# Hybrid attention and state-space layer on 8 cores: a new order for the early loads, the weight rotation and the tail

### What is the reference?

```python
proj = x @ w_in                                   # (8, 2048, 2048) @ (2048, 10280)
q, k, v, f_logit, z_att, z_ssd, xbc, dt_raw = jnp.split(proj, ...)
att = fox_attention(q, k, v, log_sigmoid(f_logit + b_forget))   # 8 heads of 128, causal
att = att * silu(z_att)
xbc = silu(causal_depthwise_conv(xbc, conv_w, conv_b))
dt = softplus(dt_raw + dt_bias)
y = ssd_chunked(xs, dt, A, Bm, Cm) + d_skip * xs  # 32 heads of 64, 8 groups, chunks of 128
y = gated_group_rmsnorm(y, z_ssd, ssd_norm_w)
h = concatenate([att, y]) @ w_out                 # (2048, 3072) @ (3072, 2048)
out = layer_norm(2 ** 0.25 * x + h, ln_g, ln_b)
```

### Which lines change?

- The first piece of x (0,0) and the weights of `fdt` are loaded as f32 through SyncE's queue, into buffers that are used later (`GBC`, and `ROWB` with `DEC`), and ScalarE and VectorE cast them.
- The ring of slots goes round plainly, 0 to 12. `fdt` and `tab` of the last quarter are computed in step 2, not step 3, and the last quarter of x is loaded after `k` of step 1, not step 2. Of head 1's weights, three pieces are loaded after that table, six with the units of step 3, one at its end; before, six came with the units and four at the end.
- Eleven blocks of `w_out` are loaded one by one behind single units of steps 29 to 31, into x pieces 1 to 11, each waiting for a unit's result (`KT`, `QT`, `GZ`).
- The table of the square root is loaded after tile 13's statistics; the last tile's final passes and stores go in three pieces of 1024, 704 and 320 columns, not four of 512.

```diff
-    queue = list(range(10)) + [0, 1, 2, 3, 4, 5, 6, 10, 11, 12, 7, 8, 9]
-    while len(queue) < 83:
-        queue.append(queue[-13])
+    queue = [n % 13 for n in range(83)]
...
+    sf = at(GBC_OFF, [128, 1024], F32, "sf")
+    sx = at(ROWB_OFF, [128, 2048], F32, "sx")
...
+    DMA("sp", [(sf[:, :], wpack[:, 0:1024])], "sf", [], sfb, -3000, 1 << 19)
+    for h in range(2):
+        DMA("sp", [(sx[:, h * 1024:(h + 1) * 1024], xT[0, 0, :, h * 1024:(h + 1) * 1024])], "sx%d" % h, [],
+            [b_sx[h]] + (sxb if h == 0 else []), -2999 + h, 1 << 19)
+    for h in range(2):
+        e = ("act", "dve")[h]
+        CPY(e, fdtw[:, h * 512:(h + 1) * 512], sf[:, h * 512:(h + 1) * 512], 512, sfb, [b_fdt[h]], -500)
+    for n in range(4):
+        e = ("act", "dve")[n % 2]
+        CPY(e, xq[0][:, n, :], sx[:, n * 512:(n + 1) * 512], 512, [b_sx[n // 2]] + sxb, [b_x00[n]], -499 + n)
-    stream = ["fdt", (0, 0), (0, 1), "k", (0, 2), (0, 3), "xs0", "q", "xs1", (1, 0), (1, 1), (1, 2), (1, 3), "B", "C",
+    stream = [(0, 1), "k", (0, 2), (0, 3), "xs0", "q", "xs1", (1, 0), (1, 1), (1, 2), (1, 3), "B", "C",
...
+    def wo_load(n, prio, gate):
+        k = n - 2
+        home = at(xoff + k * 4096, [128, 2048], BF16, "wo")
+        late_home[n] = (home, b_xq[k // 4][k % 4])
+        DMA("pool", [(home[:, :], w_out[n])], "wo%d" % n, [], [b_xq[k // 4][k % 4]], prio, 1 << 20, after=gate)
...
-            if i == 0:
-                kinds = ["fdt"] + kinds[:4] + ["tab"] + kinds[4:]
+            if s == 2:
+                kinds = ["fdt", "k", "xs0", "q", "xs1", "tab", "fdt3", "tok0", "B", "tok1", "C", "tok2", "tab3", "tok3"]
...
+                if kind in ("fdt3", "tab3"):
+                    do_unit(kind[:3], s, i, 3, t)
...
+                if kind == "tab3":
+                    for n in (0, 1, 2):
+                        slab_load((KORD[n], 1), t + n)
                 if s == 2 and kind in ("k", "xs0", "q", "xs1"):
-                    x_load(3, ("k", "xs0", "q", "xs1").index(kind), t, [KT[2][1]])
-                if s == 3 and kind in FM:
-                    slab_load((kind, 1), t)
-                elif q == 3 and 0 < i < 7 and kind in FM:
+                    x_load(3, ("k", "xs0", "q", "xs1").index(kind), t, [KT[1][1]])
+                if q == 3 and i < 7 and kind in FM:
                     slab_load((KORD[KORD.index(kind) + 3], i + 1), t + 3)
...
+                if s > 28:
+                    r = s % 2
+                    gates = {"k": KT[s % 5][1], "q": QT[r][1], "tok0": GZ[r][1], "tok1": GZ[r][1]}
+                    if kind in gates:
+                        n = 3 + 4 * (q - 1) + ("k", "q", "tok0", "tok1").index(kind) - 1
+                        if n >= 3:
+                            wo_load(n, t + 3, [gates[kind]])
             T[0] += 4.5
-            if s == 3:
-                for n in (6, 7, 8, 9):
-                    slab_load((KORD[n], 1), T[0])
-            elif q == 3 and i < 7:
+            if q == 3 and i < 7:
                 slab_load((KORD[9], i + 1), T[0])
...
-    for n in range(1, 12):
-        homes.append((at(xoff + n * 4096, [128, 2048], BF16, "wo"), b_xq[n // 4][n % 4], start[28 + n // 4] + n % 4))
+    for n in range(3, 14):
+        homes.append(late_home[n] + (0.0,))
...
-    ACT(mv[:, 0, 3:4], cc("prm", 4, 5), AF.Sqrt, 1, [b_cst], [b_mv[0]], base + 12 * TILE, bias=cc("prm", 4, 5), nptr=1)
...
-            bq = [Buf("rq%d" % j) for j in range(4)]
-            for j in range(4):
-                js = slice(j * 512, (j + 1) * 512)
+            bq = [Buf("rq%d" % j) for j in range(3)]
+            for j, (ca, cb_) in enumerate(((0, 1024), (1024, 1728), (1728, 2048))):
+                js = slice(ca, cb_)
...
+        if t == 13:
+            ACT(mv[:, 0, 3:4], cc("prm", 4, 5), AF.Sqrt, 1, [b_cst, b_st[1]], [b_mv[0]], tb + 22, bias=cc("prm", 4, 5), nptr=1)
```

More of the change, by code:

```diff
@@ L469, in build_program @@
     HAL = [(alloc([128, 4], F32, "hal"), Buf("hal%d" % i)) for i in range(4)]
+    ROWB_OFF = cur[0]
     ROWB = ring(3, [128, 512], F32, "rowb")
     DEC = ring(2, [128, 512], BF16, "dec")
+    assert cur[0] - ROWB_OFF == 8192
     CB = ring(2, [128, 128], BF16, "cb")
@@ L480, in build_program @@
     NW = ring(1, [128, 256], F32, "normw")
+    GBC_OFF = cur[0]
     GBC = ring(2, [128, 512], F32, "gbc")
@@ L507, in build_program @@
     fdtw = alloc([128, 1024], BF16, "fdtw")
-    b_fdt = Buf("fdt")
+    b_fdt = [Buf("fdt%d" % h) for h in range(2)]
+    b_sx = [Buf("sx%d" % h) for h in range(2)]
+    b_x00 = [Buf("x00_%d" % n) for n in range(4)]
     tokt = alloc([128, 4, 128], F32, "tokt")
@@ L518, in build_program @@
     late_bufs += b_tab
-    pro_bufs = b_pt + [b_tokt, b_tmp2, b_rst, b_fdt, b_idn]
+    pro_bufs = b_pt + b_fdt + [b_tokt, b_tmp2, b_rst, b_idn]
     assert cur[0] - poff >= 3 * 4096
@@ L604, in DMA @@
                     after=after)
-    DMA("sp", [(cst[:, :], cpack[:, 0:200])], "cst", [], [b_cst], 0, 102400)
+    DMA("sp", [(cst[:, :], cpack[:, 0:200])], "cst", [], [b_cst], -2000, 102400)
     KORD = ("k", "xs0", "q", "xs1", "B", "C", "tok0", "tok1", "tok2", "tok3")
-    queue = list(range(10)) + [0, 1, 2, 3, 4, 5, 6, 10, 11, 12, 7, 8, 9]
-    while len(queue) < 83:
-        queue.append(queue[-13])
+    queue = [n % 13 for n in range(83)]
     def slot_of(kind, i):
@@ L620, in slab_load @@
     def slab_load(name, prio, gate=()):
[L621 to L628, removed]
+        s = slot_of(*name)
+        o = woffs[name]
+        DMA("pool", [(slots[s][:, :], wpack[:, o:o + 2048])], "slot%d" % s, list(gate), [b_slot[s]], prio,
+            1 << 20, 300.0 if prio < -990 or name[1] > 1 else 230.0, after=pro_bufs if s >= NSLOT else ())
+        where[name] = s
     def x_load(q, j, prio, gate=()):
@@ L632, in x_load @@
             "xq%d_%d" % (q, j), list(gate), [b_xq[q][j]], prio, 1 << 20, 300.0 if q < 2 else 230.0)
-    stream = ["fdt", (0, 0), (0, 1), "k", (0, 2), (0, 3), "xs0", "q", "xs1", (1, 0), (1, 1), (1, 2), (1, 3), "B", "C",
+    sf = at(GBC_OFF, [128, 1024], F32, "sf")
+    sx = at(ROWB_OFF, [128, 2048], F32, "sx")
+    sfb = [b for _, b in GBC]
+    sxb = [b for _, b in ROWB + DEC]
+    DMA("sp", [(sf[:, :], wpack[:, 0:1024])], "sf", [], sfb, -3000, 1 << 19)
[9 more added lines that the diff above has]
+    stream = [(0, 1), "k", (0, 2), (0, 3), "xs0", "q", "xs1", (1, 0), (1, 1), (1, 2), (1, 3), "B", "C",
               "tok0", "tok1", "tok2", "tok3", (2, 0), (2, 1), (2, 2), (2, 3)]
     for n, it in enumerate(stream):
-        if it == "fdt":
-            slab_load(it, n - 1000)
-        elif isinstance(it, tuple):
+        if isinstance(it, tuple):
             x_load(it[0], it[1], n - 1000)
@@ L642, in build_program @@
             slab_load((it, 0), n - 1000)
-    DMA("sp", [(idn[:, :], cpack[:, 200:456])], "idn", [b_xq[0][0]], [b_idn], 0, 131072)
-    DMA("sp", [(rst[:, :], cpack[0:64, coffs["rst"][0]:coffs["rst"][0] + 512])], "rst", [b_xq[0][0]], [b_rst], 0, 131072)
+    DMA("sp", [(idn[:, :], cpack[:, 200:456])], "idn", [b_x00[3]], [b_idn], 0, 131072)
+    DMA("sp", [(rst[:, :], cpack[0:64, coffs["rst"][0]:coffs["rst"][0] + 512])], "rst", [b_x00[3]], [b_rst], 0, 131072)
     CPY("dve", idb[:, :], idn[:, 0:128], 128, [b_idn], [b_idb], 0)
@@ L676, in copies, with xpiece @@
         return (slice(0, 1), [1, 128, 512], b_row1[q]) if i < 2 else (slice(0, 16), [16, 8, 512], b_row[q])
+    def xpiece(q, j):
+        return b_x00 if (q, j) == (0, 0) else [b_xq[q][j]]
     def unit_fm(name, q, m, t, first=False):
@@ L685, in unit_fm @@
         else:
-            W, sl, bs = 128, slots[where[name]], b_slot[where[name]]
+            W, sl, bs = 128, slots[where[name]], [b_slot[where[name]]]
         sv = sl[:, :].rearrange("p (k w) -> p k w", w=W)
@@ L690, in unit_fm @@
                   j == 3 and k == 3, 512, False) for k in range(4)],
-                [bs, b_xq[q][j]], [bkb[bk]], 1e6 + t + 0.2 * j)
+                bs + xpiece(q, j), [bkb[bk]], 1e6 + t + 0.2 * j)
         return bk
@@ L701, in unit_tok @@
                   j == 3 and k == 3, 512, False) for k in range(4)],
-                [b_slot[s], b_xq[q][j]], [bkb[bk]], 1e6 + t + 0.2 * j)
+                [b_slot[s]] + xpiece(q, j), [bkb[bk]], 1e6 + t + 0.2 * j)
         return bk
@@ L1040, in build_program @@
         do_unit(kind, q, 0, q, due() if kind != "tab" else T[0])
+    late_home = {}
+    def wo_load(n, prio, gate):
[3 more added lines that the diff above has]
+        DMA("pool", [(home[:, :], w_out[n])], "wo%d" % n, [], [b_xq[k // 4][k % 4]], prio, 1 << 20, after=gate)
     for s in range(32):
@@ L1050, in build_program @@
             for kind in kinds:
-                t = due() if kind != "tab" else T[0]
-                do_unit(kind, s, i, q, t)
+                t = T[0] if kind in ("tab", "tab3") else due()
+                if kind in ("fdt3", "tab3"):
+                    do_unit(kind[:3], s, i, 3, t)
+                else:
+                    do_unit(kind, s, i, q, t)
+                if kind == "tab3":
```

(24 more changed lines are left out.)

### Where does the old version spend its time?

One profiled execution on the slowest core, in us unless ns is written; L12 is line 12 of the kernel. 1 busy time (PEld: TensorE's weight loads), 2 busy tenths in 40 slices (PEclk: granted clock), 3 DMA queues, 4 the chain that ended last, 5 costly groups with the idle time before them and its releaser, 6 DMA issues.

```text
span 1688.6 us, 31896 instructions; the slowest of 8 cores (1676.4 to 1688.6 us)
## 1 busy us (share of the span) xinstructions
PE 1642.1 (97%) x9108; PEld 803.3 (48%) x9108; DVE 1130.3 (67%) x2341; ACT 852.0 (50%) x1977; POOL 875.5 (52%) x1379
## 2 busy tenths in 40 slices
PE   6999799999999999999999999999999999999997
PEld 2454354455455455455554454455444544444443
DVE  2577577676876877688767876876767766444444
ACT  2767566565666567666656666666666610000000
POOL 3266455564765677467646755665656523222221
PEclk9999899999999999999999999999999999999999
DMA  9965856785458345644662464239564676444431
GB/s 152 153 88 84 142 69 85 97 120 105 110 98 145 76 95 103 119 89 90 124 84 75 90 119 78 59 77 148 124 120 98 193 199 191 137 137 137 138 94 75
DMA packets 180538, 190.55 MB, mean 113 GB/s; under 512 B 118828, under 2 KB 137004, under 8 KB 175980
## 3 DMA queue, kind: packets, MB, share of 16 engines
q1 hardware_dynamic: 164060, 125.32, 32.9%
q0 software_dynamic: 16304, 63.18, 24.1%
HBM read 198.74 MB, written 39.85 MB: 141 GB/s over the span
## 4 chain that ended last, share of the span: by engine, by line
PE 91%; DMA 6%; DVE 1%; issue 1%; ACT 1%; POOL 0%; DVEq 0%; SPq 0%; ACTq 0%; POOLq 0%
PE bank L539 91%; DMA xq<-xT 2%; DMA mixd<-yn 1%; DMA rowb<-arowd 1%; DMA slab<-wpack 1%; DVE acc L572 0%; POOL xq L600 0%; DVE xt L572 0%; ACT L550 0%; PE bank L815 0%; POOL slab L600 0%; ACT ptmp L550 0%; ACT acc L550 0%; DVE BT L572 0%; POOL t L561 0%
## 5 line engine op out<-in xcount | busy, mean ns | idle before, releaser
L539 PE MATMUL bank<-xq,slab 128*128 128x512 bf16 x3072 | 729.6, 381 | 3.2 <-DMA slab<-wpack 2.3
L539 PE MATMUL bank<-slab,xq 128*128 128x512 bf16 x2048 | 483.5, 380 | 0.0
L539 PEld LDWEIGHTS bank<-xq,slab 128*128 128x128 bf16 x3072 | 294.8, 98 | 315.5 <-issue 12.7
L572 DVE SCALAR_TENSOR_TENSOR acc<-u,cst,acc 128x512 f32<-128x512 f32 x384 | 323.2, 844 | 85.2 <-ACT acc L550 58.0
L539 PEld LDWEIGHTS bank<-slab,xq 128*128 128x128 bf16 x2048 | 197.4, 98 | 208.8 <-issue 1.9
L550 ACT ACTIVATE dec<-rowb,nb 128x128 bf16<-128x128 f32 x512 | 202.8, 397 | 32.6 <-PE bank L539 21.7
L550 ACT ACT_TABLE_LOAD x16 | 20.5, 1283 | 317.4 <-DVE mv L1155 310.6
L550 ACT ACTIVATE P<-bank,boff 128x512 bf16<-128x512 f32 x192 | 131.2, 684 | 76.1 <-PE bank L539 74.5
L539 PE MATMUL bank<-wo,mTa 128*128 128x512 bf16 x704 | 163.7, 379 | 0.0
L572 DVE SCALAR_TENSOR_TENSOR xt<-xt,bank 128x512 f32<-128x512 f32 x64 | 43.9, 686 | 141.2 <-PE bank L539 140.9
L561 POOL TENSOR_TENSOR xdd<-xtok,dtde 128x256 bf16<-128x256 bf16 x120 | 85.6, 714 | 86.5 <-PE bank L539 65.5
(11 more groups left out here) (109 smaller groups left out, 2190.5 us busy)
## 6 DMA issues: line engine op xcount, KB each, us to landing
slab<-wpack POOLq DMA_DIRECT2D x80, 512.0 KB, 8.5
rowb<-arowd SPq DMA_DIRECT2D x128, 256.0 KB, 4.4
xt<-x_tok SPq DMA_DIRECT2D x16, 1024.0 KB, 5.0
out<-xt SPq DMA_DIRECT2D x15, 1024.0 KB, 3.9
xq<-xT POOLq DMA_DIRECT2D x16, 512.0 KB, 25.7
gbc<-growd SPq DMA_DIRECT2D x32, 256.0 KB, 4.8
mixd<-yn SPq DMA_DIRECT2D x128, 64.0 KB, 2.4
wo<-w_out POOLq DMA_DIRECT2D x11, 512.0 KB, 9.6
```

Of the source, the lines that this page charges most:

```text
L539: fns.append(lambda e, o=o, a=a, b=b, s=s, t=t: e.matmul(o, a, b, start=s, stop=t))
L572: return p.op("dve", [lambda e: e.scalar_tensor_tensor(out=o, in0=a, scalar=s, in1=b, op0=op0, op1=op1)], dve_us(n, nptr) + (0.12 if nptr ...
```

### How fast was the old version?

| | before |
|---|---|
| time, median of 3 runs | 1692.46 us |
| the profiled execution's own time | 1690.16 us |
| its span (slowest core, core 0) | 1688.6 us |
| spans of the eight cores | 1676.4 to 1688.6 us |
| mean granted TensorE clock, by core | 0.993 to 0.996 |
| TensorE busy | 1642.1 us, 97% |
| VectorE, ScalarE, GpSimd busy | 1130.3, 852.0, 875.5 us |
| DMA, mean | 113 GB/s, 190.55 MB |
| chain that ended last | 91% matmuls, 6% DMA |

### Did it help?

The edit saved 0.69% of the run time.

The changed kernel takes 1682.04 us against 1693.15 us for the kernel before, medians of 20 runs each. The ratio is 0.9931 with a 95% interval of 0.9917 to 0.9945: 0.69% faster, or 11.7 us of 1693.15.

A forecast was written before the change was run, and what follows sets the result against it. TensorE was taken to bound the kernel, with 1642.1 of 1688.6 us in matmuls. Terms 1 + 9 + 2.5 + 1.7 = 14.2 us, cut to 13.5 us off 1692.5, gave 1679 us, range 1671 to 1689.

The forecast's parts named there:

- the stall near 200 us: TensorE's 8.6 us wait for VectorE's oa plus 2.9 us at low clock; 9 of 11.5 us expected back.
- The head: Start of the kernel: same bytes over a second queue begin earlier, two casts cost part; 1 us gained.
- The waits for qT and cb: Two TensorE waits of 3.8 us behind transfers, the first where several output blocks are fetched together; 2.5 us gained.
- The tail: Last tile: table load of 1.28 us leaves chain, fewer VectorE passes 0.3 us, smaller store; 1.7 us.
- The strongest counter: Near 90 us: last x quarter needed earlier, row loads wait, 15 us stall, old one stays; 1703 us, slower 0.08.

### Why was the prediction right in size and wrong in its reasons?

The time, 1682.04 us, lies 3 us above the 1679 us that were forecast, within the range. The terms of the sum:

**The main cause: the stall near 200 us.** It was right that this stall, 8.6 us and a clock of 0.70 behind it, was the prize. Counted by work done (the columns of a core's matmuls added up in order; what a matmul starts later than the work before it explains is lost), the slowest core of the kernel before loses 14.1 us between 125 and 208 us of work and that of the changed one 1.3; as medians of three other cores it is 11.1 and 1.3. Forecast were 9 us. The step that failed is the reason: "the last four weight pieces of head 1 are issued in one burst", and spreading them frees the small transfers. In the trace of before only six pieces had been issued when TensorE stopped at 191.7 us; the next two followed at 197.2 us. The DMA engines are as busy in the changed kernel in that stretch, 0.96 to 1.01, as before, 0.94 to 1.02 on seven of the eight cores. With the early table, the rotation and the load times undone the kernel took 1671.2 us against 1671.8 us with them (both with plain transfers in place of transposing ones, as all figures of experiments here), and the stall stayed away.

What replaces it is the order. The list scheduler makes a new order of every engine's instructions and issues from any change, and in more than one of these orders the stall does not come. The head of the change by itself (the first piece of x and the weights of `fdt` as f32 through SyncE's queue, with copies) brings 1680.4 us to 1673.1 us, 7.3 of the 8.6 us that the whole change brings there (by the ratios to the full kernel on each chip 6.6 of 9.6 us). The rest of the change without the head removes the stall as well, but took 1681.1 us, because its order has another one: a store of 22.5 us near 350 us, and TensorE 10.3 us idle behind it. It is not less traffic either: with the head alone 6.57 MB were moved between 170 and 215 us, against 6.74 MB before.

How the order does it has two sides, and the runs do not part them. In the order of before, VectorE's yn pass (it writes the normalised state-space rows and needs a buffer that an earlier store holds), which waited 11.2 us for a store of 23.4 us, stands directly ahead of the oa pass (attention's sum, read out of the bank that TensorE needs next); in the order with the head, oa comes first, and on GpSimd the border of u, the convolution's input, ahead of a pass on a late row load. But the store also landed sooner there, after 12.6 to 14.7 us against 13.9 to 22.8, so that yn did not wait at all, while the row loads took no less than before, 14.8 us against 12.1 in the median. And 2.1 of the 9.1 us that the kernel with the head is ahead at 208 us of work were won before 62 us. That order matters is shown by moving passes alone: with the yn pass moved, the wait for oa vanished and one of 7.2 us for cb, a copy that VectorE makes behind the convolution, came some 25 us later, 1680.9 us; with GpSimd's pass moved as well that one vanished too and 2.0 to 4.3 us for dec, the decay block made from a row load, remained, 1680.4 us. The two moves recovered a third of the loss in that stretch and none of the time. So it stays open how much of the gain is the places of these passes and how much the earlier landing; an order of before with the loads of the new head, or the reverse, was not run.

By the Trainium skill, page "TensorE: Matmul & The Clock Gate", section "Architectural detail: the array is 16× 32×32, not 1× 128×128", VectorE's and GpSimd's queues are strictly first in, first out; the rows of yn ahead of oa agree: VectorE stood idle for 11.2 us up to 199.4 us, and the last matmul that oa needs had ended at 188.8 us. By the Trainium skill, page "DMA: Bandwidth & Descriptors", section "Anatomy of one DMA — SWDGE (gpsimd) path", a lone transfer takes about 2 us and its bytes at 436 GB/s, an estimate of 2.2 us for the 64 KB store if its queue behaved alike; here it took 23.4 us behind three row loads of its queue and beside the weight pieces, and the one 5.4 us ahead of it 3.8 us, so the measurement decides.

**The head.** Forecast: 1 us gained by an earlier start. Measured: the first matmul at 14.3 us, not 10.5, since it now waits for the second half of the f32 piece and its copy, and 0.6 to 0.9 us behind after 8 to 25 us of work. The sign was wrong there. In the kernels with plain transfers this is made good soon, with 21.9 us lost against 24.0 at 62 us of work; in the full pair the cores spread too widely at that mark (22.4 to 26.5 us after) to tell. As a change of order it is the largest term.

**The waits for qT and cb, 2.5 us.** They are gone in the trace after, and the term was too small: on the slowest core of before the lag grew by 11.8 us between 1042 and 1500 us of work, where the wait for qT of 3.8 us lies, and on every core of after with a complete trace by 7.2, so 4.6 us there alone. It is not shown to be the doing of the blocks of w_out, fetched one by one. With the blocks fetched as before the kernel took 1675.7 us against 1671.8, but 2.1 us of that difference come while both kernels still have the same order of instructions, and with plain transfers even the kernel before does not have this loss (6.3 to 8.3 us in that stretch). Its cause stays open.

**The tail.** Forecast 1.7 us, measured 1.2: from the last matmul to the end 11.9 us before, 10.6 to 10.8 us after. That is about the table load of 1.28 us; of the 0.4 us for shorter passes and a smaller store nothing is seen.

**The strongest counter.** A stall near 90 us from the early quarter of x did not come: on core 0 the DMA engines rose from 0.77 to 0.95 busy between 70 and 120 us and TensorE was busy 49.75 of 50 us, against 48.43. What was not foreseen is a cost near the early table: between 104 and 125 us of work the lag grows by 4.9 us, against 0.3 before; with plain transfers by 3.4 us with it, 1.5 us with it, the rotation and the load times undone, and 0.3 us before. It shifts the table out of step 3 for no measured gain.

**The sum.** On the slowest core of each, after against before, 3.7 us are lost up to 125 us of work, 12.8 won up to 208, 2.3 won up to 333, 6.9 lost up to 1042, 4.6 won up to 1500 and 1.2 in the tail. These 10.3 us are the 10.2 by which the spans differ. That the sum of 14.2 us, cut to 13.5, came so near is in part luck: the stall and the late waits gave more than forecast, and losses that no term had took most of that back.

### What carries over to other kernels?

When an engine waits for a buffer that a store holds, look at what stands behind it in that engine's order and whether it was free to run, and at what the store itself stands behind in its queue. In a kernel with a statically scheduled order any change at the start is two changes, the thing itself and a new order for everything after; test them apart before crediting the thing, and undo each part in both directions. A stall that traffic makes moves to the next late transfer when one instruction is moved: expect to get back less than the wait that was removed.

### What did the runs show of the hardware that was not expected?

Small transfers stretch far beside large ones: of two 64 KB stores issued 5.4 us apart the first took 3.8 us and the second 23.4 us, with the DMA engines 0.87 busy in the mean from 170 to 220 us, and rows of 256 KB took up to 28.4 us (core 7, both passes moved). On SyncE's queue the row loads and stores of that stretch landed in the order of their issue, the second store 2.8 us behind a row load of 22.8 us. All 113 transposing transfers as plain ones made the kernel only 0.54% shorter (0.32 to 0.75%). The granted clock was 0.70 in the 9.5 us behind a stall of 8.6 us, and 1.00 in the same 9.5 us of the changed kernel, where TensorE had been busy without a gap; in the former it was 0.50 from 200 to 205 us, the lower level of 1.2 GHz, and 0.88 from 205 to 210 us.
